# A linear-attention layer: keys of the prefix groups with tokens in rows, beside 24 gate columns, and key sums on GpSimd

## The diff under test

The separate gate product of groups 0 to 6 is gone. The 24 gate columns (4 input, 4 forget, 16 rank) of the weights stand beside the 256 GLA key columns, and one product with the tokens as the left side gives 128 tokens x 280 columns, for each of two token tiles. ScalarE reads them out scaled per token: keys to `gk`, gates to `gate_cols`, which TensorE turns (two transposes) to `gT`. Instead of the weighed GLA keys, the decays `ekw` are turned, and VectorE multiplies them with the keys from PSUM; GpSimd's product of keys and decays is gone. The key sums are no product with ones any more: GpSimd scales its running sum and adds the weighed keys token by token, and four products with a column of ones at the end add up over the partitions. The orders of all engines and of the PSUM pairs are set anew. Group 7 keeps its own gate product.

```diff
...
 R_I, R_A, R_F, R_A2, G_PART, G_BLOCK = 0, 4, 32, 36, 64, 32
 G_ROWS = 2 * G_PART
+GKA = 256
+N_GATES = 2 * 4 + RANK
+WITH_GATES = GKA + N_GATES
...
-    USES += [(f"rbc{_g}", 2, 1), (f"gates{_g}", 1, 1), (f"cols{_o}", 2, 1), (f"K01{_g}", 3, 1)]
+    USES += [(f"rbc{_g}", 2, 1), (f"K01{_g}", 3, 1)]
     if _g < G_OWN:
-        USES += [(f"gkT{_o}", 2, 2), (f"KT{_o}", 0, 2), (f"gk{_g}", 1, 1), (f"z{_g}", 3, 1), (f"K23{_g}", 2, 1)]
-        _a, _b = 3, 2
+        USES += [(f"cols{_o}", 2, 1), (f"ekT{_o}", 0, 2), (f"KT{_o}", 2, 2), (f"gx{_g}", 1, 2), (f"gT{_g}", 3, 1),
+                 (f"K23{_g}", 0, 1), (f"z{_g}", 3, 1), (f"G0{_o}", 2, 1), (f"G1{_o}", 1, 1), (f"H0{_o}", 0, 1),
+                 (f"H1{_o}", 3, 1), (f"H2{_o}", 2, 1), (f"H3{_o}", 1, 1)]
     else:
-        USES += [(f"z{_g}", 1, 1), (f"gkT{_o}", 2, 2), (f"KT{_o}", 0, 2), (f"K23{_g}", 3, 1)]
-        _a, _b = 2, 3
-    USES += [(f"G0{_o}", 0, 1), (f"G1{_o}", 1, 1), (f"H0{_o}", _a, 1), (f"H1{_o}", _b, 1), (f"H2{_o}", 1, 1),
-             (f"H3{_o}", 0, 1), (f"n{_o}", _a, 1)]
+        USES += [(f"cols{_o}", 2, 1), (f"ekT{_o}", 0, 2), (f"KT{_o}", 2, 2), (f"gates{_g}", 1, 1), (f"K23{_g}", 2, 1),
+                 (f"z{_g}", 3, 1), (f"G0{_o}", 1, 1), (f"G1{_o}", 0, 1), (f"H0{_o}", 2, 1), (f"H1{_o}", 3, 1),
+                 (f"H2{_o}", 1, 1), (f"H3{_o}", 0, 1)]
 USES += [("MQa", 3, 1), ("MQb", 1, 1), ("MT0", 2, 1), ("GQK", 0, 2), ("MT1", 2, 1), ("MV", 1, 2), ("GV", 0, 2),
          ("CS", 3, 1)]
...
+            pool.wait_ge(gate_w_lo, 1)
+            for side, first in ((wgk_hi, 0), (wgk_lo, G_PART)):
+                for to, src, n in ((0, R_I, HEADS), (HEADS, R_F, HEADS), (2 * HEADS, R_A, RANK)):
+                    ins = nc.gpsimd.tensor_copy(side[:, :, GKA + to:GKA + to + n],
+                                                wg[:, :, first + src:first + src + n].bitcast(F32))
+            ins.then_inc(gates_beside, 1)
+
+            def add_keys(g):
+
+                if g:
+                    pool.wait_ge(keys_added, g)
+                    by_head = key_sums.rearrange("p (h n) -> p h n", h=HEADS)
+                    link(tt(by_head, by_head, over(cols[:, 8:12].unsqueeze(2), [P, HEADS, HD]), ALU.mult))
+                    link(tt(key_sums, key_sums, ktw[:, 0, :], ALU.add))
+                    ins = tt(key_sums, key_sums, ktw[:, 1, :], ALU.add)
+                else:
+                    ins = tt(key_sums, ktw[:, 0, :], ktw[:, 1, :], ALU.add)
+                ins.then_inc(keys_added, 1)
+
             for g in range(G_OWN):
+                if g == 1:
+                    xt_low(2)
                 if g:
                     weigh_keys(g - 1)
-                pool.wait_ge(ekw_ready, g + 1)
-                read_out(pool, f"gk{g}")
-                if g:
-                    pool.wait_ge(conv_done, 2 * g + 2)
-                if g == 1:
-                    pool.wait_ge(xt_lo_ready, KT // 2)
-                tt(gk[:], gk[:], ekw[:], ALU.mult).then_inc(gkw_ready, 1)
+                    add_keys(g - 1)
...
+            def keys_and_gates_out(g):
+
+                use, scale = f"gx{g}", rstd2[g % 2]
+                act.wait_ge(rstd_ready, NORM["group", g] + 1)
+                if g == 0:
+                    act.wait_ge(const_made, 1)
+                for i in range(TILES):
+                    filled(act, use, i + 1)
+                    per_token = scale[:, i:i + 1]
+                    blocks = gate_cols[:, i, :].rearrange("p (b n) -> p b n", n=G_BLOCK)
+                    run(blocks[:, 0:2, 0:HEADS], bank(use)[:, i, GKA:GKA + 2 * HEADS].rearrange("p (b n) -> p b n", b=2),
+                        ACT.Copy, scale=per_token)
+                    rank = bank(use)[:, i, GKA + 2 * HEADS:WITH_GATES]
+                    run(blocks[:, 0:2, R_A:R_A + RANK], over(rank.unsqueeze(1), [P, 2, RANK]), ACT.Copy, scale=per_token)
+                    run(blocks[:, 3, R_A:R_A + RANK], rank, ACT.Copy, scale=per_token).then_inc(gate_cols_ready, 1)
+                    if g and i == 0:
+                        act.wait_ge(gt_lo_ready, TILES * g)
+                    run(gk[:, i, :], bank(use)[:, i, 0:GKA], ACT.Copy, scale=per_token).then_inc(free_of(use), 1)
+
             def gates_high(g):
-                read_out(act, f"gates{g}")
-                run(gz[:], gT[:], ACT.Copy).then_inc(gz_hi, 1)
+                if g < G_OWN:
+                    use = f"gT{g}"
+                    filled(act, use)
+                    run(gz[:], bank(use)[:, 0, 0:OWN], ACT.Copy).then_inc(gz_hi, 1)
+                    run(gT[:], bank(use)[:, 0, 0:OWN], ACT.Copy).then_inc(free_of(use), 1)
+                    read_out(act, use)
+                else:
+                    read_out(act, f"gates{g}")
+                    run(gz[:], gT[:], ACT.Copy).then_inc(gz_hi, 1)
...
             def split_gla_keys(g):
                 for i in range(TILES):
-                    filled(act, f"gkT{g}", i + 1)
-                    run(gt_hi[:, i, :], bank(f"gkT{g}")[:, i, 0:256], ACT.Copy).then_inc(gt_hi_ready, 1)
+                    read_out(act, f"ekT{g}", i + 1)
+                    run(gt_hi[:, i, :], gk[:, i, :], ACT.Copy).then_inc(gt_hi_ready, 1)
...
             for g in range(2, G_OWN):
                 split_rows(g - 1)
-                row_logs(g)
                 split_gla_keys(g - 1)
                 filled(act, f"KT{g - 1}", 2)
                 conv_start(f"K01{g}", 0, kc, HEADS)
                 split_keys(g - 1)
+                keys_and_gates_out(g)
+                row_logs(g)
                 weights(g)
+                conv_start(f"K23{g}", 1, kc, HEADS)
                 decay_logs(g)
-                decay_exps(g)
-                conv_start(f"K23{g}", 1, kc, HEADS)
                 rows_squares(g + 1)
                 xt_high(g + 1)
+                decay_exps(g)
                 guess(("group", g + 1))
                 key_silus(g)
...
                     stt(out=xn_lo[:, i, :], in0=group_rows[g % 2][:, i, :], scalar=rstd2[g % 2][:, i:i + 1],
                         in1=xn_hi[:, i, :].bitcast(F32), op0=ALU.mult, op1=ALU.subtract).then_inc(xn_lo_ready, 1)
+            def weigh_gla_keys(g):
+                use = f"ekT{g}"
+                read_out(dve, f"gx{g}", 2)
+                for i in range(TILES):
+                    filled(dve, use, i + 1)
+                    tt(gk[:, i, :], bank(use)[:, i, 0:GKA], gk[:, i, :], ALU.mult).then_inc(free_of(use), 1)
+                read_out(dve, use, 2)
+
             def low_gla_keys(g):
-                use = f"gkT{g}"
                 for i in range(TILES):
                     dve.wait_ge(gt_hi_ready, TILES * g + i + 1)
-                    tt(gt_lo[:, i, :], bank(use)[:, i, 0:256], gt_hi[:, i, :].bitcast(F32), ALU.subtract)\
-                        .then_inc(free_of(use), 1)
+                    tt(gt_lo[:, i, :], gk[:, i, :], gt_hi[:, i, :].bitcast(F32), ALU.subtract)\
+                        .then_inc(gt_lo_ready, 1)
...
                 rbc_out(g)
-                if g == 2:
-                    weights_out(g - 1)
-                split_rows(g - 1)
-                gate_sums(g)
-                if g > 2:
-                    weights_out(g - 1)
+                split_rows(g - 1, range(0, 1))
+                conv_in(f"K01{g}", g, 0)
+                weights_out(g - 1)
+                weigh_gla_keys(g - 1)
+                weigh_keys(g - 1)
+                low_gla_keys(g - 1)
+                conv_taps(g, 0, kc, HEADS)
+                split_rows(g - 1, range(1, TILES))
                 gate_rests(g)
                 gate_scans(g)
                 new_maximum(g)
-                conv_in(f"K01{g}", g, 0)
-                low_gla_keys(g - 1)
-                conv_taps(g, 0, kc, HEADS)
-                weigh_keys(g - 1)
-                gla_key(f"gk{g}", 1, g)
+                conv_in(f"K23{g}", g, 1)
                 decay_mins(g)
                 next_maximum(g)
+                conv_taps(g, 1, kc, HEADS)
                 decay_sums(g)
-                conv_in(f"K23{g}", g, 1)
-                conv_taps(g, 1, kc, HEADS)
                 add_gla(0, g - 1)
...
                 dve.wait_ge(mt_hi_ready, kt + 1)
                 if kt == 0:
-                    own = both(use)[:, 6 * P:6 * P + HEADS * HEADS].rearrange("p (h k) -> p h k", k=HEADS)
-                    for h in range(HEADS):
-                        copy(nst[:, h:h + 1], own[:, h, h:h + 1])
+                    copy(nst[:], both(use)[:, 6 * P:6 * P + HEADS])
                 tt(mt_lo[:, kt % 3, :], both(use)[:, 0:768], mt_hi[:, kt % 3, :].bitcast(F32), ALU.subtract)\
...
+            def keys_and_gates_product(g):
+
+                use = f"gx{g}"
                 may_fill(use)
                 hi, lo = xt_of(g)
-                for j in range(2):
-                    here = slice(j * P, (j + 1) * P)
+                for i in range(TILES):
+                    here = slice(HALO + i * P, HALO + (i + 1) * P)
                     for kt in range(KT):
```

(182 more changed lines are left out.)

121 lines of the change are left out of this document (39 added, 82 removed), and 6 rows, old and new, of the table USES.

## The program it belongs to

```python
u = rmsnorm(x, g) @ w_in                     # mq mk mv mo (512 each), mi mf (4 each), gq gk (256), gv gr (512), ga (16)
mk = silu(causal_conv(mk))                   # mLSTM keys, 4 heads of 128
log_i, log_f = mi + b_i, log_sigmoid(mf + b_f)
# mLSTM, per head:  C = f*C + i * k v^T ;  n = f*n + i * k      (n: the key sum)
log_a = log_sigmoid(ga @ wa2 + ba) / 16      # GLA: a decay for each key channel
# GLA, per head:    S = diag(a)*S + k v^T
```

## Where the time went without the edit

| | before |
|---|---|
| time, median of 3 runs | 738.8 us (737.96 to 741.41) |
| profiled execution | 739.12 us, span of the slowest core 737.2 us |
| spans of the 8 cores | 734.6 to 737.2 us |
| granted TensorE clock, mean of each core | 0.995 to 0.997 |
| PE busy | 722.5 us, 98% of the span, 4912 matmuls |
| DVE busy | 544.9 us, 74% |
| ACT busy | 428.2 us, 58% |
| POOL busy | 120.2 us, 16% |
| chain that ended last | PE 82%, DVE 12%, ACT 3%, DMA 2% |

### Profiler output for the unedited kernel

The page is one execution under the profiler, slowest core; times in us unless marked ns, Lnnn a source line. Parts: engine busy times, 40 slices in busy tenths (PEclk is TensorE's granted clock), DMA queues, the critical chain, the costliest instruction groups (busy, mean ns, idle before and its releaser), DMA issues.

```text
span 737.2 us, 12378 instructions; the slowest of 8 cores (734.6 to 737.2 us)
## 1 busy us (share of the span) xinstructions
PE 722.5 (98%) x4912; PEld 654.2 (89%) x4912; DVE 544.9 (74%) x942; ACT 428.2 (58%) x767; POOL 120.2 (16%) x184
## 2 busy tenths in 40 slices
PE   7999999999999999999999999999999999999996
PEld 6998989989898988798978898998889998899984
DVE  3989789788788888985469787777666856666554
ACT  5758664636354554647555765766557755665552
POOL 8001032322215132702700010100000000000000
PEclk9999999999999999999999999999999999999998
DMA  8340407050403105452353336474465666666641
GB/s 209 92 114 1 116 2 116 4 113 1 116 1 71 47 0 172 115 171 68 105 172 116 115 115 200 144 212 127 151 180 160 206 193 191 183 192 179 201 141 57
DMA packets 47929, 89.77 MB, mean 122 GB/s; under 512 B 3392, under 2 KB 10736, under 8 KB 47744
## 3 DMA queue, kind: packets, MB, share of 16 engines
q1 hardware_dynamic: 46896, 87.21, 41.3%
q0 software_dynamic: 832, 1.78, 0.9%
q10 hardware_dynamic: 144, 0.00, 0.0%
HBM read 87.93 MB, written 1.05 MB: 121 GB/s over the span
## 4 chain that ended last, share of the span: by engine, by line
PE 82%; DVE 12%; ACT 3%; DMA 2%; issue 1%; SPq 0%; DVEq 0%; ACTq 0%
PE pair L1758 25%; PE pair L1760 25%; PE pair L1759 25%; DVE kc L1230 2%; DMA raw<-in_w_in 2%; DVE px L1269 1%; PE pair L2015 1%; DVE w_lo L1435 1%; PE pair L1778 1%; PE pair L1779 1%; PE pair L2030 1%; DVE xn_lo L1318 1%; DVE decay L1256 1%; DVE zmin L1550 1%; ACT px L651 1%
## 5 line engine op out<-in xcount | busy, mean ns | idle before, releaser
L1435 DVE SCALAR_TENSOR_TENSOR w_lo<-raw,gains,w_hi 128x512 fp32r<-128x512 f32 x176 | 131.0, 777 | 47.2 <-ACT w_hi L651 46.9
L651 ACT ACTIVATE w_hi<-raw,gains 128x512 fp32r<-128x512 f32 x176 | 121.1, 719 | 61.6 <-PE pair L1760 61.5
L1758 PE MATMUL pair<-xt_hi,w_hi 128*128 128x256 f32 (+1 forms) x384 | 108.1, 281 | 0.9 <-DVE px L1269 0.8
L1759 PE MATMUL pair<-xt_lo,w_hi 128*128 128x256 f32 (+1 forms) x384 | 107.7, 280 | 0.0
L1760 PE MATMUL pair<-xt_hi,w_lo 128*128 128x256 f32 (+1 forms) x384 | 107.5, 280 | 0.0
L1433 DVE TENSOR_TENSOR w_lo<-raw,w_hi 128x512 fp32r<-128x512 f32 x80 | 55.0, 692 | 48.6 <-ACT w_hi L651 48.6
L651 ACT ACTIVATE w_hi<-raw 128x512 fp32r<-128x512 f32 x80 | 50.3, 631 | 54.9 <-PE pair L1760 54.0
L1758 PE MATMUL pair<-xt_hi,wk_hi 128*128 128x260 f32 x256 | 73.8, 288 | 4.1 <-DVE wk_lo L1149 3.6
L1758 PEld LDWEIGHTS pair<-xt_hi,w_hi 128*128 128x128 f32 x384 | 72.4, 189 | 1.6 <-DVE px L1269 1.0
L1759 PE MATMUL pair<-xt_lo,wk_hi 128*128 128x260 f32 x256 | 72.9, 285 | 0.0
L1760 PE MATMUL pair<-xt_hi,wk_lo 128*128 128x260 f32 x256 | 72.8, 284 | 0.0
(11 more groups left out here) (362 smaller groups left out, 1869.5 us busy)
## 6 DMA issues: line engine op xcount, KB each, us to landing
raw<-in_w SPq DMA_DIRECT2D x64, 512.0 KB, 4.4
raw<-in_w_in SPq DMA_DIRECT2D x27, 512.0 KB, 4.5
raw<-in_xt SPq DMA_DIRECT2D x24, 260.0 KB, 4.6
xr<-in_xrows SPq DMA_DIRECT2D x4, 1024.0 KB, 5.4
raw<-in_wk_x SPq DMA_DIRECT2D x8, 512.0 KB, 4.3
raw<-in_w_out SPq DMA_DIRECT2D x8, 512.0 KB, 5.4
raw<-in_wq_x SPq DMA_DIRECT2D x8, 512.0 KB, 3.8
raw<-in_wv_x SPq DMA_DIRECT2D x8, 512.0 KB, 4.5
```

The costliest lines, as they stand in the source:

```text
L651: return nc.scalar.activation(to, src, func, **kw)
L1435: ins = stt(out=w_lo[:, n % RING, :], in0=src, scalar=gains[:, gain, kt:kt + 1], in1=hi, op0=ALU.mult, op1=ALU.subtract)
L1758: mm(dst, left_hi, right_hi, start=start, stop=False, skip_group_check=True)
L1759: mm(dst, left_hi, right_lo, start=False, stop=False, skip_group_check=True)
```

## Measured

Change in run time: +1.0%.

The changed kernel takes 747.1 us (median of 4 runs; the kernel before beside it 738.7), a ratio of 1.0101 with a 95% interval of 1.0069 to 1.0133: slower by 1%, where 1.5% faster had been forecast. In some executions of any kernel here the cores of one die run at a lower clock and take longer (826.8 us in one of these four), and ratios and intervals leave those out.

What follows compares the result with a forecast made beforehand. TensorE was taken to set the time in the group stage: 14 us saved in seven groups, less the start stall and late additions, leaves 10 to 11 us. Forecast 728 us, 8 times in 10 between 722.5 and 735.

Steps and rivals of the forecast that it cites:

- What was dropped on TensorE: Prefix-group stage: fewer gate matmuls and products with ones, less wider key matmuls and transposes, net 2.0 us a group, 14 in seven.
- the slope: GLA key matmuls on TensorE: 0.43 ns a column, so 48 growing from 256 to 280 columns cost 0.5 us a group.
- Late additions in every group: Every later group: gates come about 15 us later, VectorE work crowds before the six additions freeing PSUM pairs, 0 to 0.5 us.
- The stall at the start: Group 0: only one key product, about 5.8 us, between decay product and decays on TensorE; 2 to 3 us of stall.
- GpSimd's added work is off the path: Prefix-group stage: GpSimd's added work was said to be off the path; no cost was given.
- The prediction's rival: Late gate chain holds up additions, TensorE waits 2.5 us or more in every group; with the start, 742 us; slower: 0.07.

## Looking back

### Why the prediction was wrong

The prediction said 728 us: TensorE sets the time in the group stage, each of seven groups drops 2.0 us on it, 14 us in all, of which 2 to 3 us are lost to a stall at the start and 0 to 0.5 us a group to late additions. By these terms 7.5 to 12 us are left and not the 10 to 11 it went by, which would not have turned the sign. Measured were 747.1 us against 738.7, a ratio of 1.0101.

**What was dropped on TensorE: right.** A steady round went from 38.94 to 37.06 us, 1.9 us less where 2.0 was said. Matmuls of 280 columns started 0.13 us apart, as the slope had it.

**Late additions in every group, 0 to 0.5 us each: nothing in the steady groups.** From 95 to 285 us, which is group 3 to 6, TensorE has no wait in the trace; even the taps of VectorE's convolution, which grew from 483 to 928 ns in the mean, cost nothing there.

**The stall at the start: the step that failed first.** It was priced at 2 to 3 us, from the time that the decays of group 0 need. That much was about right: TensorE ran out of other work at 49.0 us, and the decays (`ekw`) were ready at 50.5; 1.4 us of this shows as a wait on the maxima (`diag`). But two more waits came, 2.9 and 3.3 us on `cols`, the copy of the turned weights. The price left out the PSUM pair: the turned decays use the pair of the turned weights just before them, and the 0.16 us copy that frees it stood in VectorE's queue behind two instructions of 1.24 us and one of 0.69:

```profile
49.59 0.91 ACT L672 ACTIVATE ekw<-decay,bend 128x256 f32<-128x256 f32 x2 [1.41 <-DVE bend L1315]
...
50.38 2.48 DVE L1364 SCALAR_TENSOR_TENSOR xn_lo<-tok,rstd,xn_hi 128x1024 fp32r<-128x1024 f32 x2
52.78 0.69 DVE L1278 TENSOR_TENSOR u<-pair,rbc 128x520 f32<-128x520 f32 x1
53.38 0.16 DVE L1219 COPY cols<-pair 128x12 f32<-128x12 f32 x1
```

```profile
53.60 1.12 PE L1942 MATMUL pair<-ident,ekw 128*128 128x128 f32 x4 [2.88 <-DVE cols L1219]
```

In the next round the turned keys of group 1 met the same thing, and there VectorE was not even busy: the copy stood behind an instruction that waited for ScalarE.

```profile
89.62 1.28 DVE L1364 SCALAR_TENSOR_TENSOR xn_lo<-xr,rstd,xn_hi 128x1024 fp32r<-128x1024 f32 x1 [4.52 <-ACT xn_hi L672]
...
91.44 0.16 DVE L1219 COPY cols<-pair 128x12 f32<-128x12 f32 x1
```

TensorE had turned these weights by 87.8 us. With that copy put first, for two groups and nothing else, the ratio fell from 1.0101 to 1.0026. This is the largest single part of the loss, about 0.75% or 5.5 us.

**The clock was not in the sum.** Behind each of the long stalls TensorE runs at the lower of its two levels (windows of the changed kernel: length, then busy us of PE, PEld, DVE, ACT and POOL, granted clock, DMA share, GB/s):

```profile
48.00:54.00 6.00, 1.74 (x13) 1.42 (x12) 5.44 (x11) 4.54 (x8) 0.00 (x0) 0.88 0.04 5
54.00:58.00 4.00, 4.00 (x19) 4.00 (x18) 1.52 (x4) 3.21 (x7) 1.76 (x2) 0.50 0.73 259
...
88.00:92.00 4.00, 0.69 (x6) 0.46 (x4) 2.34 (x5) 2.56 (x3) 0.00 (x0) 0.77 0.00 0
92.00:96.00 4.00, 4.00 (x20) 4.00 (x19) 3.38 (x9) 2.88 (x6) 0.65 (x1) 0.50 0.00 0
...
293.00:297.00 4.00, 4.00 (x11) 3.12 (x10) 3.83 (x9) 0.00 (x0) 0.00 (x0) 0.50 0.59 203
```

After 54, 92 and 293 us it is busy all the time and gets 0.50 of the clock, 1.2 GHz. The 48 matmuls of keys and gates, 6.25 us in a steady round, took 8.5 and 7.9 us, and the 24 of the first sums behind the stall at 288 us took 8.4 us instead of 5.5: 2.3, 1.7 and 2.9 us, 6.9 together, on top of 11.5 us of waits in front of them (1.4 and 2.9, 3.3, 3.9). The Trainium skill, on its page "TensorE: Matmul & The Clock Gate" (Part 1), says that a gate on the clock halves the rate after idleness; the trace agrees, with 0.50 behind each of the three stalls.

**Group 7: a loss that the prediction did not look at.** It spoke of the start and of a group in the steady state, not of the group in which the stage ends. From the turned keys of group 6 to the first turned sum the changed kernel needs 48.1 us against 37.6 before, 2 us of it a gate product that only moved there. VectorE's first addition to `px` comes 32.3 us after the round's first matmul (272.12 to 304.43) instead of 25.4 (271.79 to 297.22). TensorE meets that lateness where it first needs VectorE, on `xn_lo` (3.9 us), with the half clock behind it, and once more on `px`, the additions that free the PSUM pairs (2.4 us):

```profile
292.30 0.79 PE L1800 MATMUL pair<-xn_hi,gt_hi 128*128 128x512 f32 x1 [3.92 <-DVE xn_lo L1364]
...
312.43 0.36 PE L1800 MATMUL pair<-xt_hi,w_hi 128*128 128x260 f32 x1 [0.69 <-DVE px L1325]
...
315.07 0.39 PE L1800 MATMUL pair<-xt_hi,w_hi 128*128 128x260 f32 x1 [1.69 <-DVE px L1325]
```

In a steady round the same instruction on `xn_lo` stands as late in the queue and costs nothing: in the round of group 6 it is done at 216.6 us and the sums begin at 218.6, 20.6 us into the round. The last round has no GLA key product to fill that time, so its sums could begin 16.3 us into it, while the instruction is done after 20.1.

Moving the needed instruction forward took away 2.7 of the 48.1 us; leaving out GpSimd's additions in groups 1 to 6 took away 2.8 in the median of the cores; putting the gates early gave nothing beyond the first. So the lateness has several parts, and the two traces of core 2 nearly add up to its 6.9 us. VectorE begins the round 2.4 us later, as the product for the scales now stands behind half a key product (its copy begins 3.6 us into the round, 1.2 before); putting the scales first on TensorE made the kernel 0.3% slower, so that is no repair. GpSimd beside VectorE costs 2.2 us more than before. The kernel before and then the changed one:

```profile
276.28 0.84 DVE L1182 TENSOR_TENSOR gates<-gT 4x256 f32<-4x256 f32 x2
...
285.94 4.65 DVE L1230 SCALAR_TENSOR_TENSOR kc<-u,conv_w,kc 128x256 f32<-128x256 f32 x6
```

```profile
282.92 2.45 DVE L1232 TENSOR_TENSOR gate_cols<-gT 4x256 f32<-4x256 f32 x2
...
285.74 5.32 DVE L1286 SCALAR_TENSOR_TENSOR kc<-u,conv_w,kc 128x256 f32<-128x256 f32 x6
```

Before, the low halves of the weighed keys on GpSimd (two instructions) stood beside the first taps; now they stand beside the gate additions, and the three additions of the key sums beside the taps. The product of decays and keys, new on VectorE, takes 0.8 us, and VectorE idles 1.3 us more for other engines (1.1 for the key product, 0.2 for the gates and 1.5 for ScalarE's decays, against 0.8 and 0.7 before). No run tested these two.

**GpSimd's added work is off the path: right for the middle, wrong for the last group.** In the last group it stretches VectorE's queue, and leaving out only the additions for group 6, which fall there, made an otherwise repaired kernel 0.3% faster. It is not the main cause: without additions in groups 1 to 6 the changed kernel still measured 1.0084. The Trainium skill, "SBUF — State Buffer" (section "SBUF: two separate sides"), says that GpSimd and a VectorE instruction with two inputs in SBUF lock each other out of a shared port for a whole instruction; the trace agrees, with six taps, which read two, taking 5.32 us beside GpSimd's additions and 2.71 us once these were held back.

**The main cause, outright.** The saving of 1.9 us a round is real, and more was lost at the two ends of the stage, where work that frees or feeds TensorE stood too far back in VectorE's fixed order, and TensorE's clock halved behind the long waits. From the first scale product to the turned keys of group 2 the changed kernel took 104.0 us against 99.1 before, from there to those of group 6 it took 148.3 against 156.0, and from those to the first turned sum 48.1 against 37.6; from there to the end it took as long as before, 418.7 and 418.4. With the copies of the weights first at the start and the low halves of the rows first in group 7 (and a wait for GpSimd that is over before it comes to it), the kernel measured 738.0 us, 0.9990 of the kernel before (0.9975 to 1.0005): the loss is undone. What keeps it from being faster is shown in part. The last group still takes 45.4 us where the old one took 37.6 (39.5 with the moved gate product). The start, up to the turned keys of group 2, takes 97.2 us where a saving of 2 us a group would have left less: the wait of 1.4 us on the maxima is still there, and one of 1.9 us on the low parts of group 2's gates has come. The prediction's rival, slower by late additions in every group, named VectorE's additions rightly and the groups wrongly: 2.4 us on them in the last group, none in the steady ones.

### What to carry to other kernels

Where a stage has a beginning and an end, price the change there by itself: the filler that hides a latency in the steady round is missing in the first, and in the last it can be shorter, so that TensorE meets there a lateness of another queue that cost nothing before. For each new wait ask what frees the buffer, and where that instruction stands in its engine's order; a copy of 0.16 us behind 3 us of other work, or behind another instruction's wait, cost far more than its own time. Price a stall of TensorE of 3 to 4 us at 1.5 to 1.7 times its length, as the matmuls behind it ran at half clock here (4.3, 3.3 and 3.9 us cost 2.3, 1.7 and 2.9 more).

### What was not expected of the hardware

- A stall of 3.3 to 4.3 us of TensorE cost 1.7 to 2.9 us more behind it, at 0.50 of the clock with the engine fully busy.
- Beside GpSimd's instructions on 128 x 512 elements (1.2 to 1.6 us each), VectorE's queue lost 0.8 to 1.0 us for each of them, whichever instructions with two operands in SBUF stood there. Two of them made two gate additions on 4 x 256 elements take 2.45 us instead of 0.84, and six taps on 128 x 256 in the kernel before 4.65 instead of 2.71; three made six taps take 5.32; five made them take 7.38 in a steady round, and five small instructions on the gate rows 7.2 instead of 2.6. So it was the number of GpSimd's instructions that counted, and postponing them only chose other victims.
- VectorE's additions to `px`, which read one operand from PSUM, kept their 1.27 us beside GpSimd (264.9 to 268.7 us of the changed kernel).
